# Reordering the gated recurrence between two engines and moving the retention states to another PSUM bank

## The edit

In the input projection, ScalarE's exp and tanh of a column tile (`lru_exp`) move from ahead of the weight split to just ahead of the root. VectorE's `lru_weight` moves from the even chunk, ahead of the low-part split, to the odd one, behind the first rotary term; scan and output each move one rotary term back.

In retention, the two context state matrices of a head go to columns 128 to 383 of PSUM bank 6 instead of columns 256 to 511 of bank 4. That bank also holds the transposed keys of the context and the transposed output, so TensorE gets two more waits on ScalarE's copy of the states (`st_ev`): before the transpose of the keys of head h it waits for the copy of head h - 1, and before the last transpose of the output of head h for the copy of head h + 1.

```diff
@@ ScalarE, the loop over chunks
             if ct is not None:
                 for s in range(4 * ct, 4 * ct + 4):
                     lru_gates_out(s)
-                lru_exp(ct)
...
             if half and bi == 4:
                 tok_out(0, TILES - 1)
             if ct is not None:
+                lru_exp(ct)
                 lru_sqrt(ct)
...
-            nc.scalar.copy(lst[:, 0:2 * DK], psum[4][:, 2 * P:]).then_inc(st_ev, 1)
+            nc.scalar.copy(lst[:, 0:2 * DK], psum[6][:, P:3 * P]).then_inc(st_ev, 1)
@@ TensorE, ret_scores(h)
             mm(psum[5][:, 0:P], kT[:, h, LAT:], qT[:, h, LAT:], start=True, stop=True).then_inc(scc_ps, 1)
+            if h:
+                pe.wait_ge(st_ev, h)
             if h >= 2:
                 pe.wait_ge(rt_lo, 2 * (h - 1))
             tr(psum[6][:, 3 * P:], kT[:, h, LAT:], ident).then_inc(kt_ps, 1)
@@ TensorE, ret_values(h)
             for d in range(2):
-                last = mm(psum[4][:, (2 + d) * P:(3 + d) * P], kz[:, d, :], v_t[:, 4, hc], start=True, stop=True)
+                last = mm(psum[6][:, (1 + d) * P:(2 + d) * P], kz[:, d, :], v_t[:, 4, hc], start=True, stop=True)
             last.then_inc(st_ps, 1)
@@ TensorE, the loop over heads
             for t in range(4):
                 tr(psum[7][:, t * P:(t + 1) * P], ro_t[:, t, :], ident)
+            pe.wait_ge(st_ev, min(h + 2, HEADS))
             tr(psum[6][:, 0:P], ro_t[:, 4, :], ident).then_inc(rt_ps, 1)
@@ VectorE, the loop over chunks
-            parts = (lru_scan, lru_out) if half and bi >= 2 else ()
+            parts = (lru_weight, lru_scan, lru_out) if half and bi >= 2 else ()
             if not half and bi == 2:
                 conv_ctx()
-            if not half and bi >= 2:
-                lru_weight(bi - 2)
             for u in range(CT - 1):
                 if half and bi == 1:
                     conv_lat(u)
                 if half and bi in (2, 3):
                     rope_terms(bi - 2, (qT, kT)[bi - 2], u)
-                if parts and u < 2:
+                if parts:
                     parts[u](bi - 2)
             if m + WS < N_WOUT:
                 split_lo(dve, "dve", m + WS)
```

## What the kernel has to compute

```python
def _rglru_dir(x, wa, ba, wi, bi, lam, h0, reverse):
    r = jax.nn.sigmoid(einsum(xh, wa) + ba)
    gi = jax.nn.sigmoid(einsum(xh, wi) + bi)
    log_a = -LRU_C * r * jax.nn.softplus(-lam)
    a = jnp.exp(log_a)
    u = jnp.sqrt(-jnp.expm1(2.0 * log_a)) * gi * xf
    _, h = lax.associative_scan(_lin_combine, (a, u), reverse=reverse, axis=1)
    return h, h[:, last]

def _retention_dir(q, k, v, s0, log_g, strict):
    scores = einsum('bcihd,bcjhd->bchij', qc, kc) * d_intra
    o_inner = einsum('bchij,bcjhe->bcihe', scores, vc)
    kv = einsum('bcjhd,hj,bcjhe->bchde', kc, zeta, vc)
    s_final, s_prev = lax.scan(step, s0, kv)       # s_final is an output
    o_cross = einsum('bcihd,hi,bchde->bcihe', qc, xi, s_prev)
    return o_inner + o_cross, s_final
```

## Where the time went without the edit

| | before |
|---|---|
| time, median of 3 runs | 1478.02 us (1477.71 to 1478.69) |
| profiled execution: its time, its span | 1478.69 us, 1476.9 us |
| TensorE busy | 1364.8 us (92%) |
| VectorE, ScalarE, GpSimd busy | 670.6, 278.5, 123.5 us |
| mean granted TensorE clock | 0.964 |

### Profiler output for the unedited kernel

One profiled execution on the slowest core, in us unless ns is written; L12 is line 12 of the kernel. 1 busy time (PEld: TensorE's weight loads), 2 busy tenths in 40 slices (PEclk: granted clock), 3 DMA queues, 4 the chain that ended last, 5 costly groups with the idle time before them and its releaser, 6 DMA issues.

```text
span 1476.9 us, 25199 instructions
## 1 busy us (share of the span) xinstructions
PE 1364.8 (92%) x11028; PEld 574.9 (39%) x11028; DVE 670.6 (45%) x1235; ACT 278.5 (19%) x466; POOL 123.5 (8%) x76
## 2 busy tenths in 40 slices
PE   4899999889958999999999999999999999999992
PEld 3687676657822222222222222222233333333330
DVE  4446644532554353534535345353453534345343
ACT  6323454311410111011110101101010110101012
POOL 1223421211000000000000000000000000000000
PEclk9999999989969999999999999999999999999996
DMA  9521121686599999999999999999999999999984
GB/s 350 183 91 54 57 72 32 228 285 219 201 341 384 395 395 412 395 398 413 397 413 397 395 411 393 414 387 394 413 386 412 386 411 393 393 409 392 411 332 151
DMA packets 124275, 479.82 MB, mean 325 GB/s; under 512 B 11534, under 2 KB 13834, under 8 KB 107788
## 3 DMA queue, kind: packets, MB, share of 16 engines
q1 hardware_dynamic: 115234, 458.79, 79.2%
q0 software_dynamic: 3072, 10.49, 3.0%
q10 hardware_dynamic: 5866, 8.99, 1.9%
HBM read 464.59 MB, written 13.64 MB: 324 GB/s over the span
## 4 chain that ended last, share of the span: by engine, by line
PE 77%; DMA 12%; DVE 6%; ACT 2%; issue 1%; POOL 1%; SPq 0%; ACTq 0%; POOLq 0%; DVEq 0%
PE bank L1130 26%; PE bank L1135 13%; PE bank L1147 13%; PE bank L1152 7%; PE bank L368 4%; PE bank L369 4%; PE bank L370 4%; DMA arena<-in_exp_up 3%; DMA raw<-in_exp_up 3%; DMA late<-in_exp_up 1%; DMA raw<-in_w_out 1%; DMA raw<-in_ada_w 1%; PE bank L782 1%; PE bank L835 1%; PE bank L922 1%
## 5 line engine op out<-in xcount | busy, mean ns | idle before, releaser
L1130 PE MATMUL bank<-late,xs_t 128*32 128x512 f32 x1040 | 248.9, 598 | 9.7 <-DVE arena L1636 5.2
L1132 PE MATMUL bank<-late,xs_t 128*32 128x512 f32 x1040 | 247.7, 598 | 0.0
L1633 DVE SCALAR_TENSOR_TENSOR arena<-bank,gate,arena 64x512 f32<-64x512 f32 x64 | 73.1, 1142 | 293.5 <-ACT arena L724 291.7
L1585 DVE STREAM_TRANSPOSE arena<-arena 32x256 f32<-32x256 f32 x372 | 161.8, 435 | 72.2 <-PE bank L1152 66.5
L724 ACT ACTIVATE arena<-bank 64x512 f32<-64x512 f32 x64 | 37.7, 590 | 785.4 <-PE bank L1135 784.6
L1147 PE MATMUL bank<-late,arena 128*32 128x512 f32 x1280 | 152.4, 592 | 0.0
L1135 PE MATMUL bank<-late,xs_t 128*16 128x512 f32 x1040 | 136.5, 594 | 0.0
L1585 DVE STREAM_TRANSPOSE xs_t<-arena 32x256 f32<-32x256 f32 x192 | 83.5, 435 | 105.9 <-DMA arena<-xn_rows,slot_tok 103.2
L1130 PEld LDWEIGHTS bank<-late,xs_t 128*32 128x32 f32 x1040 | 64.8, 111 | 167.7 <-issue 161.6
L1130 PE MATMUL bank<-raw,xs_t 128*32 128x512 f32 x512 | 121.3, 592 | 6.3 <-DMA raw<-in_exp_up 5.3
L1132 PE MATMUL bank<-raw,xs_t 128*32 128x512 f32 x512 | 120.7, 593 | 0.0
(11 more groups left out here) (257 smaller groups left out, 1727.1 us busy)
## 6 DMA issues: line engine op xcount, KB each, us to landing
late<-in_exp_down SPq DMA_DIRECT2D x82, 1024.0 KB, 19.8
late<-in_exp_gate SPq DMA_DIRECT2D x65, 1024.0 KB, 21.4
late<-in_exp_up SPq DMA_DIRECT2D x65, 1024.0 KB, 22.1
raw<-in_exp_gate SPq DMA_DIRECT2D x32, 1024.0 KB, 20.5
raw<-in_exp_up SPq DMA_DIRECT2D x32, 1024.0 KB, 19.8
arena<-in_exp_gate SPq DMA_DIRECT2D x31, 1024.0 KB, 22.0
arena<-in_exp_up SPq DMA_DIRECT2D x31, 1024.0 KB, 22.0
raw<-in_ada_w SPq DMA_DIRECT2D x24, 1024.0 KB, 8.4
```

Of the source, the lines that this page charges most:

```text
L1130: mm(psum[b][32 * i:32 * i + 32, :], lat[i], g[:, j, c], start=first, stop=final)
L1132: mm(psum[b][64 + 32 * i:96 + 32 * i, :], lat[i], u[:, j, c], start=first, stop=final)
L1585: last = nc.vector.transpose(dst[:, :, 0:32], src[s0:s0 + 32, :].rearrange("p (k f) -> p k f", k=KT)[:, :, q:q + 32])
L1633: stt(hid_out(0, CAP_L, b), rows4(psum[b][64:128, :]), gate[64:128, p:p + 1], rows4(sgl[64:128, b, :]), ALU.mult, ALU.mult)
```

## Timing with the edit

New time over old: 1.0085, so slower.

The changed kernel takes 1490.03 us (median of 4 runs, 1488.59 to 1494.27), against 1477.87 us before (median of 4 runs, 1476.39 to 1478.69). The ratio is 1.0085, with an interval of 1.0063 to 1.0106, so the change costs about 12.6 us (9.3 to 15.7) by the ratio and 12.2 by the medians. The prediction said 1485.3 us; the direction was right, the size too small.

What follows compares the result with a forecast made beforehand. TensorE was taken to set the pace, held twice by the recurrence through the sigmoid's wait on VectorE. Terms 5.4 + 0.3 + 1.6 = 7.3 us gave 1485.3 us, 8 times in 10 between 1480.5 and 1488.5.

Steps and rivals of the forecast that it cites:

- The gates wait for VectorE's output, and this moves later: Recurrence: the next tile's gate products wait for ScalarE's sigmoid, which waits for VectorE's last product, ending 147.02 us; TensorE idles 2.59 us.
- 2.7 us later for each of two tiles, as the third rotary term waits for a buffer that GpSimd must read first: Recurrence, tiles 0 and 1: GpSimd's addition frees the buffer at about 144.8 us, output ends about 149.8; 5.4 us together.
- Earlier weight splits bring nothing: Weight splits of the recurrence stage: starting them earlier gains nothing, as those chunks are not waited for.
- 0.3 us for tile 2: Recurrence, last column tile: it has no rotary terms, so it was given a loss of only 0.3 us.
- The moved states: Retention: a head's last transpose waits 4.2 us for the next head's state copy, mostly hidden; costs 0.9, one head earlier 0.7.

## Afterwards

### Why the prediction was right in direction and too small

**The main cause.** VectorE's chain for a column tile of the recurrence became longer, and the sigmoid of the next tile, which TensorE waits for, hangs on its end. With this reordering alone the kernel took 1486.07 us, a ratio of 1.0061 (1.0039 to 1.0083), which is 9.0 of the 12.6 us. TensorE's waits for the sigmoid grew from 5.2 to 13.2 us. In the profile of the changed kernel the chain from the first VectorE operation to the output takes 22.4 us instead of 18.5:

| part of the chain, tile 0 | before | after |
|---|---|---|
| rotary terms ahead of the output | 2 x 2.1 | 3 x 2.1 |
| product and four scans | 4.7 | 6.7 |
| weight (two operations) | 2.9 | 4.3 |
| weight split | 2.8 | 1.7 |
| idle inside the chain | 0.9 | 0.6 |
| output | 3.0 | 2.9 |

Of the 3.9 us, 2.1 are the third rotary term and 2.0 the slower scans; the slower weight (1.4) is nearly paid for by the quicker weight split.

**"The gates wait for VectorE's output, and this moves later": right.** The output of tile 0 ended at 150.47 us instead of 147.02. With the reordering alone and the output put back directly behind the scan, each stall fell from 6.32 to 3.95 us and the kernel took 1482.40 us.

**"2.7 us later for each of two tiles, as the third rotary term waits for a buffer that GpSimd must read first": the term that was mis-sized.** Each stall grew by 3.7 us, 7.5 us for both tiles instead of 5.4. The output was put at 149.8 us and ended at 150.47, because the third rotary term began at 145.50 us and not at 144.8: it stood behind the last scan, and the scans had slowed. The buffer that the prediction named was free at 145.18 us, so its wait was real but hidden, 0.3 us behind; both hang on the same GpSimd sum, which took 2.21 us and not 1.55. Two of the four scans took 2.23 and 1.46 us where their equals took 1.28 and 0.40, as the new order puts them beside GpSimd's share of the weight split and its rotary sums. With these sums cut to 16 columns and the states in their old bank the last scan took 0.39 us again, the first addition of the output 0.82 instead of 1.74, the stall fell to 4.35 us and the kernel took 1481.99 us. Cutting the sums also frees the buffer earlier, so this run shows what slowed the scan, and not what the buffer's wait alone would have cost. The prediction costed every VectorE operation at its length in the old order. VectorE and GpSimd took turns: the third scan ended 2.4 us after GpSimd's part of the weight split had begun, and undisturbed the two take 1.26 and 1.29 us. The Trainium skill, "SBUF — State Buffer", section "SBUF: two separate sides", says that the two engines share a port pair by an exclusive lock that VectorE needs when it has two SBUF inputs; the trace agrees, since the scans take turns with GpSimd, while the operations of a rotary term, with one input in PSUM, keep 0.68 to 0.69 us beside GpSimd's work.

**"Earlier weight splits bring nothing": incomplete.** TensorE waits for those chunks in neither kernel. But exps behind the split cost by themselves: with them alone moved the kernel took 1483.01 us (1.0036), as VectorE's weight product then waits for them. With VectorE's order alone moved it took 1497.08 us (1.0123), so beside that move the later exps, with the earlier weight split that they bring, save some 9 us (1 to 18). Before, the weight product ran while ScalarE converted the weights, in time when VectorE had nothing else; the reordering puts its now 4.3 us into the chain behind the split. The prediction took that as mere reordering of equal work.

**"0.3 us for tile 2": small.** The stall there is 0.57 us.

**The moved states, put at 0.7 and 0.9 us for stalled transposes in two heads that are mostly hidden: right in mechanism, one of the two terms too small, and a third wait left out.** Of the 7.3 us that the transposes wait in the changed kernel, 4.0 us had been idle time before the score products. For head 0 the masks started 0.73 us after the weight split, as the prediction had it (0.7). For head 1 they started 2.41 us after it, not 0.9: after a stall of 4.69 us TensorE ran the eight column products in 1.69 us instead of 0.95, so the score product came later still. For head 2, for which the prediction's sum has nothing, the transpose waited 1.74 us, of which 0.4 us came back in a shorter wait behind it. Counted by how much later TensorE's next operations start, the three heads lose 0.3, 1.9 and 1.2 us, 3.4 us instead of 1.6. The move alone gave a ratio of 1.0008 (0.9984 to 1.0033), which does not tell 1.6 us from 3; its profile has the output projection 3.1 us later relative to the retention's start, that of the full change 5.6 us. In the latter TensorE waited twice for modulation weights, 2.2 us in all, where it had waited once, 1.7 us, and after the second wait it ran slow again (eight column products in 1.87 us instead of 1.05, at a granted clock of 0.50 from 335 to 341 us). How much of this a typical execution loses stays open.

**What a longer stall costs afterwards: a term that the sum does not have, and it varies.** After the stall at tile 1 TensorE ran at the lower of its two levels for a time. The view by windows, from the second to the third gate products, before and in the changed kernel (columns: window, length, busy time of PE, PEld, DVE, ACT, POOL, granted clock, DMA share, GB/s):

```profile
149.70:156.30 6.60, 6.59 (x20) 4.10 (x21) 3.08 (x4) 1.27 (x2) 3.51 (x2) 0.75 0.48 159
```

```profile
153.10:161.20 8.10, 8.04 (x21) 5.13 (x22) 1.03 (x2) 1.27 (x3) 1.26 (x1) 0.62 0.41 129
```

The same work took 1.4 us more (153.16 to 161.17 against 149.71 to 156.34) at a mean granted clock of 0.62 instead of 0.75, a mix of 1.2 and 2.4 GHz. But the reordering alone, with the same 6.3 us of idle, took 6.5 us there at 0.76. From the first gate product of tile 1 to the first score product, where these two kernels have the same program, they took 112.8 and 110.6 us, and the kernel before 102.2. So the reordering cost 8.4 to 10.6 us there against 8 us of added idle, and the difference of the two profiles is chance of the execution. The Trainium skill, "TensorE: Matmul & The Clock Gate", section "What's actually happening", says that the same kernel begins with a different number of slow products from run to run; here, in the middle of a kernel, the two profiles show the like.

**Together.** The prediction's 7.3 us were 5.7 for the recurrence and 1.6 for the moved states. The reordering alone measured 9.0 us (5.8 to 12.3), the moved states alone 1.2 (2.4 less to 4.9 more), and the whole change 12.6 (9.3 to 15.7).

### What to carry to other kernels

An operation moved out of a gap on a busy engine is not free even if the work stays equal: ask what the engine will do in the gap, and what the operation will stand in front of. For VectorE beside GpSimd, cost every operation with two SBUF inputs anew by what GpSimd runs in the new order, since its length in the old trace holds only for the old neighbours. Half of a reordering can cost more than the whole (18 against 9 us here, TensorE's waits 19.7 against 13.2), so try the halves before judging either.

### What the runs showed of the hardware that was not expected

A VectorE scan of 128 columns took 0.40 us alone and 1.46 us with a GpSimd addition ahead of it; GpSimd's two rotary sums took 3.59 us, the first of them 2.21 us beside the scans, where one alone takes 1.26 us. And equal stalls of TensorE, 6.3 us, were followed by 6.5 us in one execution and 8.0 us in another for the same products.
